# Router on unnormed transposed tokens among the mixer's last products, and a sixth weight buffer

## The diff under test

The router's matrix is multiplied by the feature scale once for each layer, and the shift times the router's matrix is summed to one row, so that the router takes x itself, transposed, and the logits are its product times the token's reciprocal root plus that row. x is transposed and routed piece by piece among the four pieces of the last product. The normed rows go to DRAM only; both tiles are normed on ScalarE. The two buffers for gathered rows are zeroed by GpSimd and no longer by VectorE. The order of the features is k * 128 + p in place of p * 8 + k, so the weights are laid out anew on the host. The ring has six buffers in place of five; the room comes from smaller work areas and from a descriptor scratch of 4 KB for the software DMA queue, set by hand where the default was used.

```diff
-SLOT, SLOTS = 4096, 5
-WORK = 15872
+SLOT, SLOTS = 4096, 6
+WORK = 15616
...
-        nc = bacc.Bacc("TRN2", target_bir_lowering=False, num_devices=1)
+        nc = bacc.Bacc("TRN2", target_bir_lowering=False, num_devices=1, dynamic_dma_scratch_size=4096)
...
 (TensorE)
+            def routed_rows(tag, layer, cols, after_slot):
...
+                product(0, 0)
+                b = take("shift_row", layer)
+                t.wait_ge(*at("route_scaled", layer))
+                products(b[:, 0:n], [(ones[:, :], shift_sum[layer])]).then_inc(*done(T, ("filled", "shift_row", layer)))
+                product(0, 1)
+                after_slot()
+                turn_x(0, 0)
+                product(BANK, 0)
+                turn_x(0, 1)
+                route(0, 0)
+                product(BANK, 1)
+                after_slot()
+                turn_x(BANK, 0)
+                route(0, 1)
+                turn_x(BANK, 1)
+                route(BANK, 0)
+                route(BANK, 1)
...
-            product_rows("w_out", mix_cols, KD, D, lambda: next(behind, None))
+            routed_rows("w_out", "one", mix_cols, lambda: next(behind, None))
             for _ in behind:
                 pass
-            normed_cols(1, h_rows, router("one"))
...
 (VectorE)
+            def scale_route(layer):
...
+                fold(n)
+                v.wait_ge(*at("route", layer))
+                ts(total_, route_w[:, 0, :], shift[:, 0:1], None, ALU.mult).then_inc(*done(V))
+                for k in range(1, KD):
+                    own()
+                    stt(total_, route_w[:, k, :], shift[:, k:k + 1], total_, ALU.mult, ALU.add).then_inc(*done(V))
+                own()
+                tt(route_w, route_w, affine[:, n, 1].unsqueeze(2).to_broadcast([P, KD, route_w.shape[2]]), ALU.mult
+                   ).then_inc(*done(V, ("route_scaled", layer)))
...
+            def last_cols(layer):
+                v.wait_ge(*at("filled", "x_cols", layer, BANK, 1))
+                copy(x_cols[:, 4:8, P:2 * P], bank_of["x_cols", layer, BANK, 1][:, :].rearrange("p (k t) -> p k t", k=4)
...
-                for rows_ in m["rows"]:
-                    nc.vector.memset(rows_, 0.0).then_inc(*done(V, ("zeroed_rows", layer)))
+                own()
                 for i in range(TT):
                     v.wait_ge(*at("filled", "logits", layer, i))
-                    tt(logits[:, i, :], bank_of["logits", layer, i][:, 0:n_grp + n_exp], route_b, ALU.add
-                       ).then_inc(*done(V, ("drained", "logits", layer, i)))
+                    stt(logits[:, i, :], bank_of["logits", layer, i][:, 0:n_grp + n_exp], small[:, 4 + i:5 + i], shift_row[layer],
+                        ALU.mult, ALU.add).then_inc(*done(V, ("drained", "logits", layer, i)))
...
-            fold(1)
+            scale_route("one")
...
             normalize(1, "w_out")
-            normed_cols(1, h_cols)
             experts("one", filters())
...
 (ScalarE)
-                act(h_rows[:, 1, :], x[:, 1, :], ACT.Copy, scale=small[:, 5:6]).then_inc(*done(A, ("normed", n, 1)))
+                for i in range(TT) if n in AFFINE.values() else (1,):
+                    act(h_rows[:, i, :], x[:, i, :], ACT.Copy, scale=small[:, 4 + i:5 + i]).then_inc(*done(A, ("normed", n, i)))
...
                 load_sqrt()
...
+                square(0, 0)
+                square(0, 1)
+                cols(0, 0)
+                square(BANK, 0)
+                cols(0, 1)
+                cols(BANK, 0)
+                square(BANK, 1)
...
 (GpSimd)
+            def zero_rows(layer, tag):
+                for c0 in range(0, D, BANK):
+                    for i in range(TT):
+                        g.wait_ge(*at("squared", tag, c0, i))
+                for rows_ in expert_views(layer)["rows"]:
+                    nc.gpsimd.memset(rows_, 0.0).then_inc(*done(G, ("zeroed_rows", layer)))
```

More of the change, by code:

```diff
@@ L194, in build @@
         slot_ids = sb("slot_ids", [P, 32], U32)
-        small = sb("small", [P, 384])
+        small = sb("small", [P, 360])
         banks = [ctx.enter_context(nc.psum_tensor(f"bank{i}", [P, BANK], F32)) for i in range(8)]
@@ L219, in build @@
         resets, norm_w = part_of(constants, 192, (P,)), part_of(constants, 320, (6, KD))
-        router_in = part_of(constants, 368, (2, 336))
+        router_in = [part_of(constants, at_, (n,)) for at_, n in ((368, 336), (704, 264))]
         c_cols = lambda v: v.rearrange("(p k) -> p k", k=KD)
@@ L232, in build @@
         stats = small[:, 0:8]
-        half_sums = small[:, 376:380]
-        idle = small[:, 383:384]
+        half_sums = small[:, 348:352]
+        idle = small[:, 352:353]
         ws_t = spare_cut(1024, A_HEADS, P)
@@ L293, in build @@
         QW = D // 4
-        room = cut(11776, SLOT)
+        room = cut(11520, SLOT)
         slots += [room, spare[:, 0:SLOT]]
@@ L358, in build @@
         for name_, place_, n_ in (("one", 0, 36), ("two0", 1, 20), ("two1", 0, 20)):
-            ROUTER[name_] = (router_in[:, place_, 0:KD * n_].rearrange("p (k n) -> p k n", k=KD),
-                             router_in[:, place_, KD * n_:KD * n_ + n_])
+            ROUTER[name_] = (router_in[place_][:, 0:KD * n_].rearrange("p (k n) -> p k n", k=KD),
+                             router_in[place_][:, KD * n_:KD * n_ + n_])
+        x_cols = cut(4096, KD, TOKENS)
+        shift_sum, shift_row = ([router_in[1][:, at_:at_ + n] for n in (36, 20, 20)] for at_ in (184, 224))
+        shift_sum, shift_row = ({name: views[j] for j, name in enumerate(ROUTER)} for views in (shift_sum, shift_row))
         def expert_views(layer):
@@ L461, in rest_loads @@
                     s.wait_ge(*at("put_back", layer, EXPERTS[layer][0] * EXPERTS[layer][1] // 2 - 1))
+                    s.dma_start(h_rows[:, :, :], h_kept[layer].rearrange("(i p) d -> p i d", p=P)).then_inc(*landed(f"{R}_rows_in", (R, "rows")))
                     for ex, (n_gate, n_up, n_down) in enumerate(rest_plan(layer)):
@@ L584, in normed_cols @@
                     made.then_inc(*done(T, ("filled", "cols", tag, k0)))
[L585 to L603, removed]
             def rows_to_cols(tag, piece, n):
@@ L627, in product_rows, with product, turn_x, route @@
                     after_slot()
+            def routed_rows(tag, layer, cols, after_slot):
+                route_w, route_b = ROUTER[layer]
+                n, logits = route_b.shape[1], {}
+                def product(c0, i):
+                    ws = weights(tag, c0)[:, 0:KD * BANK].rearrange("p (k n) -> p k n", k=KD)
+                    b = take(tag, c0, i)
+                    keys = [("filled", tag, c0, i)] + ([("spent", tag, c0)] if i == TT - 1 else [])
+                    products(b[:, :], [(cols[:, k, i * P:(i + 1) * P], ws[:, k, :]) for k in range(KD)]).then_inc(*done(T, *keys))
+                def turn_x(c0, i):
+                    b = take("x_cols", layer, c0, i)
+                    t.wait_ge(*at("added", tag, c0, i))
+                    for k in range(4):
+                        made = transpose(b[:, k * P:(k + 1) * P], x[:, i, c0 + k * P:c0 + (k + 1) * P])
+                    made.then_inc(*done(T, ("filled", "x_cols", layer, c0, i)))
+                def route(c0, i):
+                    if c0 == 0:
+                        logits[i] = take("logits", layer, i)
+                    t.wait_ge(*at("drained", "x_cols", layer, c0, i))
+                    made = products(logits[i][:, 0:n], [(x_cols[:, c0 // P + k, i * P:(i + 1) * P], route_w[:, c0 // P + k, :]) for k in range(4)],
+                                    start=c0 == 0, stop=c0 > 0)
+                    if c0:
+                        made.then_inc(*done(T, ("filled", "logits", layer, i)))
+                product(0, 0)
[15 more added lines that the diff above has]
+                route(BANK, 1)
             def modulation(name, rep_at, w, b_row, groups, first):
@@ L721, in turn_rows @@
                         for k in range(4):
-                            made = transpose(b[:, k * P:(k + 1) * P], m["rows"][pr % 2].rearrange("p (f k) -> p k f", k=KD)[:, k0 + k, :])
+                            made = transpose(b[:, k * P:(k + 1) * P], m["rows"][pr % 2][:, (k0 + k) * P:(k0 + k + 1) * P])
                         made.then_inc(*done(T, ("filled", "picked", layer, pr, k0)))
@@ L809, in rest @@
                     t.wait_ge(*at("drained", "act", layer, pairs - 1))
+                    t.wait_ge(*at(R, "rows"))
+                    for k in range(KD):
+                        for i in range(TT):
+                            made = transpose(banks[k // 2][:, k % 2 * TOKENS + i * P:k % 2 * TOKENS + (i + 1) * P], h_rows[:, i, k * P:(k + 1) * P])
+                    made.then_inc(*done(R + "_tensor", (R, "turned")))
+                    t.wait_ge(*at(R, "cols"))
                     def down(ex, ft, n):
@@ L1109, in tensor_program @@
             t.wait_ge(*at("drained", "values2", 7))
-            product_rows("mla_o", h_cols, KD, D, step)
```

(91 more changed lines are left out.)

28 lines of the change are left out of this document (14 added, 14 removed).

## What the kernel has to compute

```python
x = x + g1[:, None, :] * y                      # y: the mixer's last product, z @ w_out
h = modulate(rms_norm(x, norm_ffn_g[i]), sh2, sc2)
# rms_norm: x * rsqrt(mean(x*x, -1) + EPS) * g ; modulate: h * (1 + scale) + shift
g_prob = softmax(t @ wg + bg)                   # t = h, router over 4 groups
e_logits = t @ we + be                          # router over the experts of each group
# best group of a token, its two best experts, their weights
a = silu(t @ w_gate[e]) * (t @ w_up[e])
out = out + combine[:, e:e + 1] * (a @ w_down[e])
```

## The kernel as it stood

| | |
|---|---|
| median of three runs | 1574.19 us (1570.38 to 1589.99) |
| the profiled execution | 1580.19 us, span 1578.3 us |
| TensorE matmul busy | 1336.6 us (85%) |
| VectorE, ScalarE, GpSimd busy | 565.6, 273.7, 173.9 us |
| DMA | 472.87 MB, mean 300 GB/s; the sync engine's queue 66.9% of 16 engines |
| store of the normed rows, issue to landing | 5.9 us (layer one), 6.9 us (later two) |
| gather of a pair's rows, issue to landing | 10.5 us (layer one), 11.1 us (later two) |

### Profiler output for the unedited kernel

The page is one execution under the profiler, slowest core; times in us unless marked ns, Lnnn a source line. Parts: engine busy times, 40 slices in busy tenths (PEclk is TensorE's granted clock), DMA queues, the critical chain, the costliest instruction groups (busy, mean ns, idle before and its releaser), DMA issues.

```text
span 1578.3 us, 14763 instructions
## 1 busy us (share of the span) xinstructions
PE 1336.6 (85%) x5994; PEld 674.8 (43%) x5994; DVE 565.6 (36%) x1227; ACT 273.7 (17%) x581; POOL 173.9 (11%) x202
## 2 busy tenths in 40 slices
PE   3998889787799999999898686896987998886986
PEld 1454345543243343434433333344442885544332
DVE  1455435523333143232333335323223334623223
ACT  2202622011010011101101133212111112102110
POOL 0000110020001101101110203100112002200112
PEclk9999899686889999999999888996999899996998
DMA  9845894744989999999999846953998620662995
GB/s 366 341 186 194 303 383 162 267 143 158 418 333 410 423 426 415 396 424 409 393 424 391 324 161 273 391 228 104 395 427 325 250 82 18 254 236 94 421 428 210
DMA packets 49019, 472.87 MB, mean 300 GB/s; under 512 B 11899, under 2 KB 12174, under 8 KB 21704
## 3 DMA queue, kind: packets, MB, share of 16 engines
q1 hardware_dynamic: 33080, 430.79, 66.9%
q0 software_dynamic: 14656, 37.02, 6.8%
q10 hardware_dynamic: 1200, 3.94, 0.6%
HBM read 468.03 MB, written 29.96 MB: 316 GB/s over the span
## 4 chain that ended last, share of the span: by engine, by line
PE 66%; DMA 15%; DVE 10%; ACT 4%; issue 3%; POOL 1%; SPq 0%; DVEq 0%; POOLq 0%; ACTq 0%
PE bank L565 28%; PE bank L749 15%; PE bank L785 9%; DMA weights<-in_up_one 7%; PE bank L570 5%; PE bank L913 4%; PE bank L639 3%; DMA work<-h_two,slot_ids 3%; DMA weights<-in_mod_one_cols 2%; PE bank L922 2%; DMA weights<-in_both_two 2%; ACT work L1984 1%; POOL x L2325 1%; DMA spare<-in_ada_b 1%; DVE small L1176 1%
## 5 line engine op out<-in xcount | busy, mean ns | idle before, releaser
L749 PE MATMUL bank<-weights,work 128*64 128x512 f32 x1408 | 351.3, 619 | 21.4 <-DMA weights<-in_up_one 16.3
L749 PEld LDWEIGHTS bank<-weights,work 128*64 128x64 f32 x1408 | 116.8, 142 | 236.5 <-issue 198.1
L785 PE MATMUL bank<-weights,work 128*64 128x512 f32 x704 | 159.8, 603 | 12.5 <-ACT work L2069 12.3
L570 PE MATMUL bank<-ident,work 128*128 128x128 f32 x582 | 97.1, 307 | 61.3 <-DVE work L1169 22.7
L565 PE MATMUL bank<-work 64*128 64x128 f32 (+9 forms) x808 | 117.5, 307 | 11.8 <-DVE work L1744 4.3
L570 PEld LDWEIGHTS bank<-ident,work 128*128 128x128 f32 x582 | 74.0, 175 | 109.3 <-DVE work L1169 32.3
L785 PEld LDWEIGHTS bank<-weights,work 128*64 128x64 f32 x704 | 53.5, 139 | 103.2 <-issue 103.2
L565 PEld LDWEIGHTS bank<-work 128*64 128x64 f32 (+2 forms) x808 | 69.7, 169 | 61.8 <-issue 32.1
L1458 DVE TENSOR_TENSOR work<-bank,work 128x512 f32<-128x512 f32 x16 | 11.1, 692 | 230.7 <-PE bank L749 230.7
L1173 DVE SCALAR_TENSOR_TENSOR work<-bank,work,gates_row 128x512 f32<-128x512 f32 x64 | 48.0, 750 | 120.3 <-PE bank L785 120.1
L2058 ACT ACTIVATE work<-bank 128x512 f32<-128x512 f32 (+1 forms) x32 | 15.7, 490 | 407.3 <-PE bank L749 407.3
(11 more groups left out here) (295 smaller groups left out, 1406.0 us busy)
## 6 DMA issues: line engine op xcount, KB each, us to landing
weights<-in_gate_one SPq DMA_DIRECT2D x32, 2048.0 KB, 14.1
weights<-in_up_one SPq DMA_DIRECT2D x32, 2048.0 KB, 14.3
weights<-in_down_one SPq DMA_DIRECT2D x32, 2048.0 KB, 13.4
weights<-in_mod_two_cols SPq DMA_DIRECT2D x24, 2048.0 KB, 11.9
weights<-in_both_two SPq DMA_DIRECT2D x24, 2048.0 KB, 16.3
weights<-in_mod_one_cols SPq DMA_DIRECT2D x12, 2048.0 KB, 14.0
weights<-in_down_two SPq DMA_DIRECT2D x12, 2048.0 KB, 16.9
weights<-in_hy_in_cols SPq DMA_DIRECT2D x6, 2048.0 KB, 16.0
```

What stands on the lines that cost most here:

```text
L570: return nc.tensor.transpose(out_ap, in_ap, ident[0:in_ap.shape[0], 0:in_ap.shape[0]])
L749: made = nc.tensor.matmul(b[halves64[c], 0:width], cols[c][:, k, :], ws[:, k, :], start=k == 0, stop=k == KD - 1, skip_group_check=True)
L785: made = nc.tensor.matmul(b[halves64[c], :], m["act_cols"][j][:, ft, halves64[c]], wd[c][:, ft, hs], start=ft == 0, stop=ft == n_ft - 1, s ...
```

## A guess before measuring

Bounds: a serial chain over four engines between mixer and experts, and the weight stream in layer one's experts. 18 + 5 + 5 + 5 = 33 us off 1574 gives 1541; predicted 1542 us, 1528 to 1557 in 8 of 10 cases.

## On the chip

The kernel now needs 2.9% less time.

| | before | after |
|---|---|---|
| median | 1573.8 us (1570.4 to 1590.0, 4 runs) | 1530.5 us (1528.6 to 1532.5, 4 runs) |
| ratio | | 0.9705, 95% interval 0.9638 to 0.9773: faster |
| the profiled execution's span | 1578.3 us | 1528.5 us |
| TensorE matmul busy | 1336.6 us | 1303.0 us |
| mean granted clock | 0.915 | 0.932 |

The ratio is of means, so the one run of 1590.0 us before, slower than its three fellows by some 16 us, weighs in it, and without that run it would be 0.973.

What follows compares the result with a forecast made beforehand.

Steps and rivals of the forecast that it cites:

- the two sources: What bounds the kernel where the change acts: a serial chain from mixer to experts, and the weight stream in layer one's experts.
- the work moved ahead of the mixer's last product: On TensorE: two groups of four transposes, half a group of eight router products and one small product, some 3.5 us.
- the buffer's gain in the two later layers' experts: In the two later expert stages, taken as half as long as layer one's: 5 us together.
- The serial chain from the gated product to the logits: Between mixer and experts: 15.5 us falls to about 9; less half a microsecond, 6 us in each of three layers, 18 us.
- The step that failed: Chain costs on TensorE: four transposes 1.09 us, half a group of eight router products 0.9 us.
- two parts leave the chain: Router no longer waits for the norm; half of the transposes and router products sit among the mixer's products.
- The store of the normed rows: After the chain: normed rows leave later and their store may end last, so half a microsecond is taken off.
- the gain of the chain: From mixer to experts: 15.5 us falls to about 9 in each of three layers, before half a microsecond is taken off.
- The sixth buffer: Layer one's experts: one more resident 2 MB block at 403 GB/s, 5 us, and less DMA rest, 5 us.
- The loop from down product to up load: Layer one's experts: breaking it gives back perhaps a third of the 3% of 480 us the DMA engines rest, 5 us.
- the strongest way to a slower kernel: 61 indirect transfers queue, each expert pair waits about 1 us more, stream gain lost: about 1590 us; over 2% slower 0.03.

## Review

### Why the prediction was too cautious

The forecast was 1542 us, 32 less than before, with 1528 to 1557 as its range (its terms add to 33 us, so to 1541). The median is 1530.5, 43 less; by the ratio of the runs, 0.9705, it is 1527.4, just below the range. The direction and the two sources were right, and the sum was too small. Two terms failed: the work moved ahead of the mixer's last product was put at 3.5 us in each layer and took 2.0, and the buffer's gain in the two later layers' experts was put at 5 us together and measured 12.9.

The main cause of what was measured is two gains of about 20 us that add. With the router's move alone (five buffers) the kernel took 1553.6 us, with the buffer alone 1554.8, with both 1530.5, and with neither 1573.3 beside them. The profile puts 20.8 us between mixers and experts and 21.2 us in the expert stages.

The serial chain from the gated product to the logits. It took 15.5 us. The forecast left 5.5 us of it behind the last product and put 3.5 us ahead, 9 in all, so 6.5 us gained. Measured were 5.1 us behind (5.0 in the last layer) and 2.0 ahead, so 8.4 us gained. The step that failed took the durations of transposes and router products from a stretch in which the granted clock was 0.50 behind a wait of 4.5 us. Without that wait the clock is 0.95 and the same four transposes take 0.60 us for 1.09. The same step also took one tile's four router products for half of a group of eight, 0.9 us, both ahead of the last product and behind it. The trace shows four such products as eight matmuls, and these took 1.76 us in that stretch and 0.98 us at the higher clock, so by luck 0.9 is near what they cost now.

The interleaving. The forecast said that two parts leave the chain, the norm and the work put among the mixer's products. Only the first is worth anything. With all transposes and router products put after the last product the kernel took 1531.1 us, and the logits came 0.7 to 1.5 us sooner than in the changed kernel, counted from the first product. In layer one of that kernel TensorE did the same transposes and router products as the kernel before, and all behind the last product, in 5.5 us at a clock of 1.00 for 10.5 us at 0.50; the wait of 4.5 us in front of them was gone. So about half of what the router's move gives there is the wait, and half the low clock behind it.

The store of the normed rows. Half a microsecond in each layer was taken off in case it ended last. In the two later layers it cost nothing, and in layer one 4.4 us (first expert product 4.0 us sooner, where the others gain 8.4). Its cause is GpSimd's loads for the filters, which were under way beside the store and the first gather: with those loads issued after the first gathers that stretch was 4.2 us shorter. Over three layers the gain of the chain was put 5.7 us too low (19.5 for 25.2) and the cost of the store 2.9 us too low (1.5 for 4.4); the second error took back half of the first, and 20.8 us were left where 18 were forecast.

The sixth buffer. For layer one 5 us of head start and 5 us of better rate were forecast; measured were 8.3, of which about 5.9 are one block less to bring and 2.5 the rate (with five buffers and then six: 516.1 and 507.6 us at 391 and 393 GB/s). The loop from down product to up load, which was said to hold the stream back, cost little with five buffers. At four buffers the stream is held back: there the kernel took 1673 us, the rate was 336 GB/s, and layer one's experts took 606.8 us with 69.9 us of waits for up blocks. For the two later expert stages, called half as long (each is a quarter, 129 and 130 us of 516), 5 us together were forecast; they gave 7.0 and 5.9. A head start of one block does not shrink with the length of the stage; this is the term that was sized worst, 5 for 12.9. Single traces of one number of buffers differ by up to 3 us in these stages, but every trace with six buffers (122.4 to 124.4 us) is shorter than every trace with five (127.3 to 130.6).

The descriptor scratch was the strongest way to a slower kernel, 1590 us. With the router moved and five buffers it made no difference, 1553.1 with 4 KB and 1553.6 without, and gathers landed in 10.5 to 10.9 us.

The rest. 8.0 us of the difference of the two spans lie where nothing was forecast, 4.6 of them in the stretch from layer one's experts to the mixer's last product (`mla_o`) of the second layer. That stretch took between 140.9 and 150.8 us in eight traces without any order by what was changed, so I do not count it as an effect of the change.

### What to carry to other kernels

Durations read in a stretch after a wait can carry a low clock that goes with the wait: look at the granted clock of the stretch, and when a change removes the wait, reckon the rest of it by rows at the full clock. Take what is only needed later (here the norm, which scales the logits linearly) off the path first; putting work among other products brought nothing here on top of that. A weight buffer more gave 8, 7 and 6 us in the three expert stages (one block takes about 5), so about as much in the two short ones as in the one four times as long. One fewer than five cost far more, 120 us, so count how many buffers the running work holds before choosing; that this count is what makes the step is argued here and not shown.

### What the runs showed of the hardware

GpSimd's zeroing of two 128 x 1024 areas ran from 347.15 to 348.99 us, and a VectorE operation on 128 x 2 numbers that began at 348.01 took 1.00 us and ended with it; before, when VectorE did the zeroing itself later, the same operation took 0.17 us. After, and then before:

```profile
348.01 1.00 DVE L1203 TENSOR_SCALAR small<-small 128x2 f32<-128x2 f32 x1
```
```profile
346.78 0.17 DVE L1170 TENSOR_SCALAR small<-small 128x2 f32<-128x2 f32 x1
```

The two later layers show the same, 1.00 us with ends 0.02 us behind the zeroing's. With all transposes and router products put after the last product the operation began 0.64 us later in layer one, at 348.65, took 0.49 us, and again ended, at 349.14, with the zeroing, at 349.12. So its length follows the end of the zeroing in these traces, though no run moved the zeroing. It stands between the squares and the root: the root and the norm of the stored rows come 0.8 us later for it in the changed kernel, and the logits at most 0.7 us, since the last router product ended at 348.91. The Trainium skill (SBUF — State Buffer, Who interferes with whom) says that the two engines share one pair of ports, that it is an exclusive lock held for a whole instruction, and that such a scalar operation on VectorE can need it. By that page the small operation waited for the memset, and these traces agree.

The cost of a buffer was far from even: 23 us from six to five, 120 us from five to four.
